# An encoder block on eight cores, rewritten: expert weights cast on the way into SBUF, two stages fused, GLA work placed inside attention

## The diff under test

The program is rewritten; what it computes is the same.

- No copy of the weights is made in DRAM (the list `pieces` is empty). Every expert's weights are read once as float32 and cast by the DMA into one of eleven SBUF slots: 3 experts while attention runs, 8 in the output stage, 21 in the expert stage, each when the expert eleven before it has been used.
- Norm, MLA projections and GLA projections form one loop over the 16 token tiles.
- Attention takes exponentials of 128x1024 instead of 128x512, and the probabilities are now the stationary operand against 65 columns of values and a one. Decay products and GLA scan are issued among the attention steps.
- GLA output, output projection, second norm and routing form one loop.
- An expert's tokens are gathered by index from the normed rows (128 rows an expert and 32 for the excess; 160 in all, where before it was 192; beyond that a fallback runs), and its results are added into the output in DRAM by a scatter with addition. There is no combine. The four scatters of a group of experts and the one for their excess rows are ordered among each other through the names `og`.

```diff
-        def stage_w(i):
-            e_ = ORDER[i]
-            dma("pool", wbf[e_ * 128:(e_ + 1) * 128, :], bass.AP(wexp_d, e_ * 128 * 6144, [[6144, 128], [1, 6144]]), writes=["wbf%d" % e_])
-            S.dma_since_barrier.pop()
...
-        def load_w(i):
-            e_ = ORDER[i]
-            s_ = i % NRING
-            extra = []
-            if i < NRING and s_ >= NPRE:
-                extra = ["mixT_g", "mixT_m"] if s_ == NPRE else ["wo"]
-            dma("sp", wsl[s_][:, :], wbf[e_ * 128:(e_ + 1) * 128, :], reads=["wbf%d" % e_], writes=["wgu%d" % s_, "wdn%d" % s_] + extra)
...
-        def m_S(i):
-            e_ = ORDER[i]
-            y_ops.append(dma("sp", bass.AP(ybuf, e_ * CAP * D, [[D, HT], [HT * D, 2], [1, D]]), yv[i % NY][:, :, :],
-                             reads=["yv%d_%d_%d" % (i % NY, s, c) for s in range(2) for c in range(2)], writes=["ye%d" % e_]))
...
-        for t in range(NT):
-            b = t % NYT
-            for k in range(2):
-                idma(yt[b][:, k, :], None, ybuf[:, :], posY[:, t // 4, k, t % 4:t % 4 + 1],
-                     ally + ["posY"], ["yt%d_%d" % (b, k)])
-            for k in range(2):
-                stt(X[:, t, :], yt[b][:, k, :], gtN[:, t // 4, k, t % 4:t % 4 + 1], X[:, t, :], ALU.mult, ALU.add,
-                    ["yt%d_%d" % (b, k), "gtN", "X%d" % t], ["X%d" % t])
-            final_ops.append(dma("sp", out_d[t * 128:(t + 1) * 128, :], X[:, t, :], reads=["X%d" % t]))
...
+        NDIR = 11
+        pieces = []
+        piece_i = [0]
...
+        st_S0(0)
+        for step in range(NT + 2):
+            if step == 1:
+                late_consts()
+            if step < NT:
+                ev = st_S1(step)
+                st_S2(step)
+                if step >= 1:
+                    stage(2, [ev])
+            if 0 <= step - 1 < NT:
+                st_S4(step - 1)
+            if step + 1 < NT:
+                st_S0(step + 1)
+            if 0 <= step - 2 < NT:
+                st_S5(step - 2)
+            if step < NT:
+                st_S3(step)
+            if 0 <= step - 1 < NT:
+                st_rope(step - 1)
+            if step < NT:
+                st_E1b(step)
...
+        def load_direct(i, j, after=()):
+            e_ = ORDER[i]
+            dma("pool", wsl[i][:, j * 2048:(j + 1) * 2048], bass.AP(wexp_d, e_ * 128 * 6144 + j * 2048, [[6144, 128], [1, 2048]]),
+                writes=["ws%d_%d" % (i, j)], nbytes=128 * 2048 * 4, after=after)
...
+        def refill(i, j):
+            e_ = ORDER[i]
+            s = i % NDIR
+            dma("pool", wsl[s][:, j * 2048:(j + 1) * 2048], bass.AP(wexp_d, e_ * 128 * 6144 + j * 2048, [[6144, 128], [1, 2048]]),
+                writes=["ws%d_%d" % (s, j)], nbytes=128 * 2048 * 4)
+
...
+        bgs = {}
+        for k in range(16):
+            d_, r_ = divmod(k, 8)
+            hp, blk = divmod(r_, 4)
+            s1, s2, s3 = decay(d_, hp, blk)
+            g0 = 8 + k * 8
+            bgs.setdefault(g0, []).append(s1)
+            bgs.setdefault(g0 + 4, []).append(s2)
+            bgs.setdefault(g0 + 6, []).append(s3)
+        bgs.setdefault(8 * 17, []).append(scan_g)
+        for s in range(31):
+            g0 = 8 * 17 + 2 + int(s * 3.4)
+            if s % 2 == 0:
+                bgs.setdefault(g0, []).append(lambda s=s: scan_tr(s))
...
+        def att_S(g):
+            u, j = divmod(g, 8)
+            h, qg = divmod(u, 4)
+            b = g % 2
+            for a in range(2):
+                kt = 2 * j + a
+                Sops[h].append(mm(P[2 * b + a], QKb[0:96, h, 1, kt * 128:(kt + 1) * 128], QKb[0:96, h, 0, qg * 512:(qg + 1) * 512],
+                                  True, True, ["kT%d" % kt] + ["qT%d" % (qg * 4 + s) for s in range(4)], [PN[2 * b + a]]))
+            exps[g] = act(pbuf[g % 3][:, :, :, :].rearrange("p a s n -> p (a s n)"), PP[b][:, :], AF.Exp,
+                          [PN[2 * b], PN[2 * b + 1]], ["pbuf%d" % (g % 3)], scale=scl_att)
+
+        def att_PV(g):
+            u, j = divmod(g, 8)
+            h, qg = divmod(u, 4)
+            ob = 4 + u % 2
+            O = P[ob][:, 0:264].rearrange("p (s d) -> p s d", s=4)
+            for a in range(2):
+                kt = 2 * j + a
+                for s in range(4):
+                    mm(O[:, s, 0:65], pbuf[g % 3][:, a, s, :], vA[:, kt, h, 0:65], kt == 0 and s == 0, kt == 15 and s == 3,
+                       ["pbuf%d" % (g % 3), "vA%d" % kt], [PN[ob]], skip=True)
+            if j == 7:
+                rn = "rcp%d" % (u % 2)
+                recip(rcp[u % 2][:, :], O[:, :, 64], [PN[ob]], [rn])
+                par = h % 2
+                tt("dve", osb[qg][:, :, par * 64:par * 64 + 64], O[:, :, 0:64], bl(rcp[u % 2][:, :], 64), ALU.mult, [PN[ob], rn],
...
+        for g in range(NG + 2):
+            if g < NG:
+                att_S(g)
+            for f in bgs.get(g, []):
+                f()
+            if g >= 2:
+                att_PV(g - 2)
+            if g < NG and g % 4 == 1 and g < 8 * 28:
+                stage(1, [exps[g]])
+            if g < NG and g % 8 == 2:
+                edirect(g // 8)
...
+        for step in range(NT + 3):
+            if step < NT:
+                O1(step)
+            if 0 <= step - 1 < NT:
+                O3(step - 1)
+            if 0 <= step - 2 < NT:
+                O4(step - 2)
+                if step + 1 < NT:
+                    o_load(step + 1)
+                if step % 2 == 1:
+                    for j in range(3):
+                        load_direct(3 + (step - 2) // 2, j)
+            if step < NT:
+                O2(step)
+            t = step - 3
+            if 0 <= t < NT:
+                O5(t)
+                if t % 4 == 3:
+                    route(t // 4)
+
...
+        def gath(i):
+            e_ = ORDER[i]
+            idma(gx[i % NGX][:, :], None, h2d[:, :], lt[:, e_, 0:1], ["lt"] + h2n, ["gx%d" % (i % NGX)], 262144,
+                 bounds_check=S_LEN - 1, oob_is_err=False)
...
+        def scat(dst_idx, src, names, wnames):
+            o = idma(out_d[:, :], dst_idx, src, None, names, wnames, 1048576, compute_op=ALU.add)
+            final_ops.append(o)
+            return o
...
+            y_, yn = yv[i % 3], "yv%d" % (i % 3)
+            if i % 2:
+                act(y_[:, :], PP[3][:, :], AF.Copy, ["P6", "P7", "lt"], [yn], scale=ltF[:, e_, 1:2])
+            else:
+                ts("dve", y_[:, :], PP[3][:, :], ltF[:, e_, 1:2], None, ALU.mult, None, ["P6", "P7", "lt"], [yn])
+            y_ops.append(scat(lt[:, e_, 0:1], y_[:, :], [yn, "lt"] + (x1n if qd == 0 else []), ["og%d" % l_]))
+
+        def m_DX(qd):
+            for ch in range(2):
+                for l_ in range(4):
+                    i = qd * 4 + l_
+                    s_ = i % NDIR
+                    wv = wsl[s_][:, 4096:6144].rearrange("p (c n) -> p c n", c=2)
+                    for fh in range(2):
+                        mm(P[6 + ch][32 * l_:32 * l_ + 32, :], hid[qd % 2][:, l_, fh, CM:CAP], wv[:, fh, ch * 512:(ch + 1) * 512],
+                           fh == 0, fh == 1, ["hd%d_%d" % (qd % 2, l_), "ws%d_2" % s_], [PN[6 + ch]])
+            act(yx[:, :], PP[3][:, :], AF.Copy, ["P6", "P7", "ltx"], ["yx"], scale=ltxF[:, qd, 1:2])
+            y_ops.append(scat(ltx[:, qd, 0:1], yx[:, :], ["yx", "ltx"], ["og%d" % l_ for l_ in range(4)]))
...
+        for i in range(NE + 1):
+            if i < NE:
+                m_GU(i)
+                if i + NDIR < NE:
+                    pass
+            if i + 2 < NE:
+                m_T(i + 2)
+                if i + 2 + NGX - 2 < NE and i + NGX < NE:
+                    gath(i + NGX)
+            if i % 4 == 1 and i // 4 + 1 < 8:
+                gathx(i // 4 + 1)
+            if i % 4 == 2 and i // 4 + 1 < 8:
+                m_TX(i // 4 + 1)
+            if i >= 1:
+                m_D(i - 1)
+                if (i - 1) % 4 == 3:
+                    m_DX((i - 1) // 4)
+                    for k in range(i - 4, i):
+                        if k + NDIR < NE:
+                            refill(k + NDIR, 2)
+            if i < NE and i + NDIR < NE:
+                refill(i + NDIR, 0)
+                refill(i + NDIR, 1)
```

More of the change, by code:

```diff
@@ L56, in t, with reg, _touch @@
         return self.tiles[name]
+    FREE = ("P", "qT", "kT", "sgd", "wbf", "lpre", "h2d", "x1d", "og", "ls_")
+    def reg(self, name, lo, nbytes, grp=None):
+        t = self.t(name)
+        assert not t.touched and t.hi == 0, name
+        t.lo, t.hi, t.grp = lo, lo + nbytes, grp
+        return name
+    def _touch(self, t):
+        assert not t.dead, "tile used after its place was given away: " + t.name
+        if t.touched:
+            return
+        t.touched = True
+        if t.hi == 0:
+            assert t.name.startswith(self.FREE), "no place: " + t.name
+            return
+        for o in self.ranged:
+            if o.lo < t.hi and t.lo < o.hi and (t.grp is None or t.grp != o.grp):
+                o.dead = True
```

(235 more changed lines are left out.)

1509 lines of the change are left out of this document (659 added, 850 removed).

## What the kernel has to compute

```python
h = rms_norm(x, norm1_gain)
proj = h @ w_in                                   # 1984 columns: GLA q,k,v,gate,decay | MLA q,kv,rope
# GLA, 4 heads (dk 64, dv 128), chunks of 64, forward and backward:
#   S_t = diag(exp(g_t)) S_{t-1} + k_t v_t^T,  o_t = q_t S_t;  then rms_norm * silu(gate)
# MLA, 8 heads (q,k 96 wide after QK-norm and rope, v 64 wide): full softmax attention over 2048 keys
x = x + concat([gla_out, mla_out]) @ w_out
h = rms_norm(x, norm2_gain)
# router: best of 4 groups, then best 2 of its 8 experts -> gate (T, 32), 2 nonzeros per token
hid = silu(h @ w_gate[e]) * (h @ w_up[e])         # 1024 -> 256, for each expert e
x = x + sum_e gate[:, e] * (hid_e @ w_down[e])    # 256 -> 1024
```

## Baseline

| | us |
|---|---|
| time, median of 3 (1575.05 to 1584.25) | 1575.44 |
| span of the profiled execution, slowest core | 1582.6 |
| PE busy | 905.8 (57%) |
| ACT busy | 684.6 (43%) |
| DVE busy | 621.9 (39%) |
| POOL busy | 373.2 (24%) |
| DMA queues, software and hardware | 36.7% and 27.5% of 16 engines' span |
| stretch 0 to 200 (norm): PE, ACT, DVE busy | 15.0, 38.0, 37.6 |
| stretch 715 to 805 (GLA projections): PE busy | 83.7 |
| stretch 905 to 1110 (scan, GLA output, output projection begins): PE busy | 150.0 |
| stretch 1110 to 1200 (routing): PE, DVE busy | 60.0, 59.2 |

### Its profile

One profiled execution on the slowest core, in us unless ns is written; L12 is line 12 of the kernel. 1 busy time (PEld: TensorE's weight loads), 2 busy tenths in 40 slices (PEclk: granted clock), 3 DMA queues, 4 the chain that ended last, 5 costly groups with the idle time before them and its releaser, 6 DMA issues.

```text
span 1582.6 us, 20276 instructions; the slowest of 8 cores (1537.9 to 1582.6 us)
## 1 busy us (share of the span) xinstructions
PE 905.8 (57%) x5205; PEld 445.5 (28%) x5205; DVE 621.9 (39%) x963; ACT 684.6 (43%) x1503; POOL 373.2 (24%) x459
## 2 busy tenths in 40 slices
PE   0000244554999898989952198882770877677400
PEld 0000122332222222234410024440330755465300
DVE  0300434553344444421167594321673322222254
ACT  0300546664898998942254474321331322322200
POOL 4000035555300000000099873220223000000152
PEclk9999987875999999999955555556895888989755
DMA  2399479970999999994000003028114999999598
GB/s 46 85 164 171 134 85 114 107 94 1 131 109 109 108 112 109 111 108 72 1 1 0 0 2 54 1 77 274 54 54 125 315 322 318 329 324 336 186 317 286
DMA packets 52409, 211.61 MB, mean 134 GB/s; under 512 B 11586, under 2 KB 13412, under 8 KB 46660
## 3 DMA queue, kind: packets, MB, share of 16 engines
q0 software_dynamic: 16912, 82.46, 36.7%
q1 hardware_dynamic: 35380, 127.82, 27.5%
HBM read 212.83 MB, written 105.05 MB: 201 GB/s over the span
## 4 chain that ended last, share of the span: by engine, by line
PE 34%; DMA 24%; issue 11%; POOL 10%; ACT 7%; SPq 7%; DVE 7%; DVEq 0%; ACTq 0%; POOLq 0%; another core or an unknown queue 0%
PE pb L437 32%; DMA y_rows<-yv 11%; SPq L410 7%; DMA yt<-y_rows,posY 4%; POOL pr L422 4%; DMA gcol<-q_norm_gain 2%; DMA xt<-x 2%; PE pb L441 2%; DMA gqkr<-q_norm_gain 2%; POOL rg L422 2%; POOL Sst L446 2%; ACT pbuf L414 1%; DMA rbias<-b_router_expert 1%; POOL kdT L422 1%; DVE hb L433 1%
## 5 line engine op out<-in xcount | busy, mean ns | idle before, releaser
L414 ACT ACTIVATE pbuf<-pb 128x512 bf16<-128x512 f32 x512 | 260.4, 596 | 31.5 <-PE pb L437 30.7
L437 PE MATMUL pb<-pbuf,vA 128*128 128x512 bf16 x512 | 193.4, 378 | 27.6 <-ACT pbuf L414 18.8
L437 PE MATMUL pb<-qhT,khT 96*128 96x512 bf16 x512 | 185.0, 382 | 1.5 <-ACT khT L414 1.5
L717 DVE RECIPROCAL rcb<-pb 64x512 f32<-64x512 f32 x32 | 107.4, 3355 | 164.9 <-PE pb L437 164.9
L441 PE MATMUL pb<-ident,hb 128*128 128x128 bf16 x256 | 28.1, 275 | 194.1 <-DVE hb L433 111.1
L437 PE MATMUL pb<-wsl,hid 128*96 128x512 bf16 x256 | 72.5, 406 | 67.2 <-ACT yv L414 66.0
L1018 POOL DMA_INDIRECT yt<-y_rows,posY x32 | 36.6, 1143 | 309.8 <-issue 286.3
L437 PEld LDWEIGHTS pb<-pbuf,vA 128*128 128x128 bf16 x512 | 49.0, 96 | 211.3 <-issue 211.2
L437 PE MATMUL pb<-xT,wsl 128*128 128x192 bf16 x1024 | 108.0, 273 | 0.0
L437 PEld LDWEIGHTS pb<-xT,wsl 128*128 128x128 bf16 x1024 | 102.0, 111 | 10.6 <-issue 3.9
L446 DVE COPY yv<-pb 96x512 f32<-96x512 f32 x64 | 43.9, 687 | 99.3 <-DMA y_rows<-yv 51.7
(11 more groups left out here) (173 smaller groups left out, 1745.8 us busy)
## 6 DMA issues: line engine op xcount, KB each, us to landing
w_bf<-w_exp POOLq DMA_DIRECT2D x32, 1536.0 KB, 117.4
wsl<-w_bf SPq DMA_DIRECT2D x32, 1536.0 KB, 18.0
y_rows<-yv SPq DMA_DIRECT2D x32, 768.0 KB, 13.2
h_rows<-pad SPq DMA_DIRECT2D x2, 6144.0 KB, 83.7
hs<-h_rows SPq DMA_DIRECT2D x32, 384.0 KB, 18.8
xt<-x SPq DMA_DIRECT2D x16, 512.0 KB, 4.6
X<-x SPq DMA_DIRECT2D x16, 512.0 KB, 27.0
out<-X SPq DMA_DIRECT2D x16, 512.0 KB, 9.6
```

The costliest lines, as they stand in the source:

```text
L414: return op("act", lambda e: e.activation(out=out, in_=in_, func=func, **kw), reads=reads, writes=writes, n=fsz(out))
L437: return op("pe", lambda e: e.matmul(out, lhsT=lhsT, rhs=rhs, start=start, stop=stop), reads=reads, writes=writes, n=fsz(rhs) * (4 if rhs. ...
L717: op("dve", lambda e, vrows=vrows, srows=srows, ob=ob: e.reciprocal(out=rcb[vrows, :], in_=P[ob][srows, :]), reads=[PN[ob]], writes=["rcb" ...
```

## Expected

Stages were summed by their own limits: attention bound by ScalarE, decay by GpSimd, experts and combine by DMA before. 265 + 345 + 190 + 400 = 1200, with 10 us at the end 1210 us, range 1110 to 1350.

## Timing with the edit

Run time went down by 24.7%.

The kernel takes 1188.34 us (median of 4 runs, 1188.11 to 1191.09), the kernel before 1576.08 us: a ratio of 0.7533, 95% interval 0.7506 to 0.7559. The profiled execution took 1189.5 us on its slowest core. The other cores end 40 to 52 us earlier.

What follows compares the result with a forecast made beforehand.

Steps and rivals of the forecast that it cites:

- first loop: Norm, MLA and GLA projections as one loop: 16 us a tile, 265 us in all, where 485 stood.
- attention: Attention with decay products and scan inside: 345 us, where attention took 320, the decay stretch 100 and the scan about 50.
- output: GLA output, projection and routing overlapped: 175 us where about 250 stood, plus 15 until the first expert's tokens are there.
- experts: Expert stage: 400 us with casts, gathers, scatters and gaps, where 280 plus 102 for the combine stood.
- the end: After the experts: 10 us, taking the sum from 1200 to 1210 us.
- The term of the exponentials: In attention: half as many exponentials, twice as wide, save their fixed part, perhaps 50 of 260 us.
- The press on TensorE: In attention: 2048 short matmuls, each with a weight load, press on TensorE; part of the 345 us, no own size.
- gains nothing itself: Dropping the staging, which filled idle DMA time during attention, brings no gain of its own; the gain lies in fused stages.
- the way to a slower kernel: Casts at 14 us, slow additions, scatters draining the queue, fallback running: experts 780 us, kernel near 1600; slower given 0.04.

## Looking back

### Why the prediction was right

The forecast was 1210 us, between 1110 and 1350; 1188 came out. The main cause of the gain is that work which had waited its turn now runs side by side: the first three stages went from 487 to 222 us, and the decay products and scan, 172 us as stages of their own, run inside an attention that is no longer than before (296 us). A run shows the second: with decay and scan moved out again the kernel took 1300.75 us, so that hiding alone is worth about 110 us. Of the first, 67 to 86 us are stores of padding that no longer stand in front of the token tiles; how much the fusing brought is an estimate. Leaving out the staging, a copy of the weights in bfloat16 made in DRAM ahead of the experts, is no part of the gain: with staging put back for the 21 late experts the kernel took 1094.79 us, 94 less.

That the sum came so near is in part luck. Its four terms (first loop, attention, output, experts) missed by -43, -49, +41 and -15 us, and the end took 55 us where 10 stood; together that is -21.

- *The first loop, said to take 265 us at 16 us a token tile.* Right in direction, too long: 222. Three things lie in it. The old norm stage stood still for most of its time behind its own DMA queue, which its chain of waits shows (start, us, what):

```profile
1.98 29.67 DMA gqkr<-q_norm_gain
32.18 38.72 DMA gcol<-q_norm_gain
73.11 24.54 SPq L410
97.69 43.06 SPq L410
140.96 16.90 DMA xt<-x
```

  The first two rows are waits for small loads of gains, ahead of most token tiles in the queue, which was past them at 71 us. The two queue pieces are the issuing of 12 MB of padding; the third pair of token tiles came only after it. The new kernel has no padding stores of that size, issues its third token tile at 11 us, and has one long wait in its chain at the start, 35 us for weights:

```profile
4.78 35.42 DMA TMb<-w_in_v
```

  With the padding moved behind the norm, the old kernel began attention 71 to 104 us earlier on its cores, 67 to 86 without what the gain loads add on two of them (and lost that again to a wait which the move made). The other part is the fusing: in the old MLA stretch TensorE was busy 92 of 195 us at a granted clock of 0.75, in the new loop 167 of 185 us at 0.95, now that the GLA projections stand among the steps of the MLA chain:

```profile
60.00:245.00 185.00, 167.39 (x1465) 102.51 (x1464) 120.14 (x228) 135.55 (x366) 87.15 (x192) 0.95 0.14 47
```

  By these figures, of the 265 us that the first three stages got shorter on core 0 the padding is some 76 (104 less the 28 of the gain loads there) and the gain loads some 60 (71 less 11), which leaves some 130 for the fusing. That is an estimate; no run shows the gain loads or the fusing apart. The forecast named only the fusing.

- *Attention, said to take 345 us where 320 stood, with 50 saved on wider exponentials, 40 added by the decay products and short matmuls pressing on TensorE.* 296, as long as before, counted from its first exponential to what follows it (296 there too, not 320). The term of the exponentials was mis-sized: they are busy 249.9 us where 260.4 stood, 10 saved and not 50. One of 1024 takes 1025 ns and one of 512 takes 596, which is 0.838 ns an element and 167 ns apart from it. Their durations add up to 262 us where 305 stood, 43 less; but 45 us of the 305 had been overlapped by a neighbour and only 12 of the 262 are. The Trainium skill, on the page "ScalarE: Activation LUTs", section "What ACT_TABLE_LOAD costs", gives 186 ns and 0.833 ns an element for an activation with immediate scale and bias, and about 93 ns of overlap between neighbours; the rows before come near that (167 ns, 0.838 ns, and 305 less 260, over 512, which is 87 ns). The press on TensorE had the wrong sign. The 2048 short matmuls are 108.3 us busy where this line stood before:

```profile
L437 PE MATMUL pb<-pbuf,vA 128*128 128x512 bf16 x512 | 193.4, 378 | 27.6 <-ACT pbuf L414 18.8
```

  ScalarE's idle time in front of the exponentials, ended by TensorE, fell from 30.7 to 8.2 us with them. With decay and scan taken out, attention takes 262 us, 34 less than before; carrying them costs it 35, where they take 144 alone.

- *Output, routing and the first tokens, said to take 190 us.* 231, which cancels much of the first two errors. TensorE is busy 125 us of the 208 us stretch and VectorE 118: no engine is full there, and more overlap was assumed than the loop has. Which of its waits sets the pace was not tried.

- *Experts, said to take 400 us, of them 220 for 21 casts, 70 to 140 for scatters with addition, and gaps.* 385 before the fallback. The mechanism was right: without the casts core 0 ends 173 us earlier (8.2 us an expert against the 10.5 put down; the 14.8 us for 2 MB from which that came give 11.1), without the additions 65 us earlier (45 for the kernel), and the DMA share is 1.03 in the stretch from 770 to 870 us while TensorE is busy 43%. That the gaps come from the order of the scatters is not shown, since no run changed the order.

- *Dropping the staging "gains nothing itself".* Right, and too mild. It loses 94 us: the copies fit into time that the first loop and attention leave to the DMA engines (attention takes 300 us with them and 297 without), and the expert stage, in which these engines are full, reads twice the bytes without them. Whether a part of the 94 us comes from the queue that the loads share with gathers and scatters was not tried apart.

- *The fallback, named only in the way to a slower kernel.* The fallback is the path for an expert with more than 160 rows. It does run, on core 2. Its index arithmetic, weight load and one tile take 55 us on the core that then ends last:

```profile
1134.66 0.66 DVE L1531 TENSOR_TENSOR fy<-cntF,rtc 128x480 f32<-128x480 f32 x1 [0.19 <-DVE fh L1536]
...
1152.41 0.97 POOL L1473 DMA_INDIRECT fw<-w_exp,fI  x1 [0.30 <-issue]
...
1182.48 1.60 POOL L1482 DMA_INDIRECT out<-fyv,fl  x1 [14.39 <-DVE fyv L1581]
```

  With it kept from running, the kernel took 1157.52 us, 31 less. The sum had no term for it but 10 us at the end; the other terms' errors made up for that.

### What to carry to other kernels

Look at which resource each stage leaves idle, and move work of the other kind there: matmuls of one projection into the latency of another, decay products bound by GpSimd and a scan behind a softmax bound by ScalarE, and the narrowing of weights into a stage without DMA traffic. A pass over memory that seems wasted (here the copies of 21 experts' weights) can pay when it runs where the DMA engines are idle and halves the bytes where they are full. When a capacity is cut (192 rows to 160), price the path that takes over, since one core's overflow is the whole kernel's time.

### What the runs showed of the hardware that was not expected

- A 512 KB scatter with addition landed 8.7 us after its issue (median), the same without addition 3.9 us; GpSimd was busy 1.55 us issuing one with addition and 0.96 us without.
- Gathers of 256 KB landed 36.1 us after their issue (median) while casts of weights ran on the same queue, and 5.9 us without the casts.
- With the DMA engines full, a stretch with casts from float32 landed 177 GB/s in SBUF and DRAM, the same stretch with bfloat16 loads 264 GB/s.
- With stores of padding that no one waits for ahead of loads on the same queue, ScalarE waited 75.7 us for the load behind them; moved later, the stores held up the reuse of the 96 partitions of zeros that they read by up to 106.3 us.
